# Narrow heads' state products in groups of steps, samples' outputs in one place, in a hybrid decoder step on 8 cores

### What is the reference?

```python
D_MODEL, SEQ, DEC_BATCH, DEC_SEQ = 1024, 1024, 8, 8
H_A, DK_A, DV_A = 4, 64, 128     # GLA
H_B, DK_B, DV_B = 4, 128, 128    # HGRN2
def step(S, xs):
    qi, ki, vi, bi = xs
    q_in = qi * jnp.exp(bi)
    k_in = ki * jnp.exp(-bi)
    att = jnp.where(mask, jnp.einsum('bhtk,bhsk->bhts', q_in, k_in), 0.0)
    o = jnp.einsum('bhtk,bhkv->bhtv', q_in, S) + jnp.einsum('bhts,bhsv->bhtv', att, vi)
    b_last = bi[:, :, -1:, :]
    S = jnp.exp(b_last[:, :, 0, :])[..., None] * S + jnp.einsum(
        'bhsk,bhsv->bhkv', ki * jnp.exp(b_last - bi), vi)
    return S, o
...
x = x + mixer(rmsnorm(x, g_mix), ...)          # h @ w_in, the heads, o @ w_o
x = x + (silu(h @ w1) * (h @ w3)) @ w2         # h = rmsnorm(x, g_ffn)
```

### What does the change do?

The wide and the narrow heads of a step are taken apart: `s_wide(i)` stands where `s_step(i)` stood, and `s_narrow(steps)` does the narrow heads of steps 0 to 2 behind `s_wide(2)`, of 3 and 4 behind the local state, of 5 and 6 behind `s_wide(6)`, and of 7 at the end. The narrow part of `m` gets four buffers (`ma`) instead of two, and `read_m` becomes two ScalarE instructions. A new semaphore `pe_n` counts narrow steps; the loads that overwrite an `S i`, and the reader of bank 5, wait on it. The local state's piece moves behind `s_wide(4)` and takes the wide heads first. The sample's output is made at one point of `m_tile(6)` instead of three points of `m_tile(6)` and `m_tile(7)`. The amount of matmul work is unchanged.

```diff
-        m = [at(XH + 4096 + KC * s, f"m{s}", [P, KC]) for s in range(2)]
+        mb = [at(XH + 4096 + HB * P * s, f"mb{s}", [P, HB * P]) for s in range(2)]
+        ma = [at(XH + 5120 + SA * P * s, f"ma{s}", [P, SA * P]) for s in range(4)]
...
             if kind == "S":
-                return pe_s, i + 1
+                return pe_n, i + 1
...
                 if i >= 2:
                     act.wait_ge(pe_s, i - 1)
-                flat = ps[:, 2 * (i % 2):2 * (i % 2) + 2, :].rearrange("p b n -> p (b n)")[:, 0:KC]
-                nc.scalar.activation(m[i % 2][:], flat, ACT.Copy,
-                                     scale=pv[:, V_GMIX + i:V_GMIX + i + 1]).then_inc(m_act, 1)
+                if i >= 4:
+                    act.wait_ge(pe_n, i - 3)
+                flat = ps[:, 2 * (i % 2):2 * (i % 2) + 2, :].rearrange("p b n -> p (b n)")
+                g = pv[:, V_GMIX + i:V_GMIX + i + 1]
+                own(nc.scalar.activation(ma[i % 4][:], flat[:, 0:SA * P], ACT.Copy, scale=g))
+                nc.scalar.activation(mb[i % 2][:], flat[:, SA * P:KC], ACT.Copy, scale=g).then_inc(m_act, 1)
...
-            dve.wait_ge(pe_s, KD)
+            dve.wait_ge(pe_n, KD)
...
-            def s_step(i):
+            def s_wide(i):
...
                 for h in range(HA, NH):
-                    mm(ps[:, 4, V * (h - HA):V * (h - HA + 1)], m[i % 2][:, P * (h - SA):P * (h - SA + 1)], w[:, V * h:V * (h + 1)],
-                       start=i == 0 and h == HA, stop=i == KD - 1, skip_group_check=True)
-                for h in range(HA):
-                    s, lo, kw = head_rows(h)
-                    last = mm(ps[lo:lo + kw, 5, V * s:V * (s + 1)], m[i % 2][:, P * s + lo:P * s + lo + kw], w[:, V * h:V * (h + 1)],
-                              start=i == 0 and s == 0, stop=i == KD - 1, skip_group_check=True)
+                    last = mm(ps[:, 4, V * (h - HA):V * (h - HA + 1)], mb[i % 2][:, P * (h - HA):P * (h - HA + 1)],
+                              w[:, V * h:V * (h + 1)], start=i == 0 and h == HA, stop=i == KD - 1, skip_group_check=True)
                 last.then_inc(pe_s, 1)
...
+            def s_narrow(steps):
+
+                for i in steps:
+                    w = raw_of(U["S", i])
+                    for h in range(HA):
+                        s, lo, kw = head_rows(h)
+                        last = mm(ps[lo:lo + kw, 5, V * s:V * (s + 1)], ma[i % 4][:, P * s + lo:P * s + lo + kw],
+                                  w[:, V * h:V * (h + 1)], start=i == 0 and s == 0, stop=i == KD - 1, skip_group_check=True)
+                    last.then_inc(pe_n, 1)
...
             for i in range(KD - 2):
                 m_tile(i)
-                piece(PIECES[i])
+                if PIECES[i] != "state_loc":
+                    piece(PIECES[i])
                 if i:
-                    s_step(i - 1)
-            m_tile(KD - 2, {3: lambda: piece("o_s", 0), 6: lambda: piece("o_s", 1)})
-            s_step(KD - 3)
-            m_tile(KD - 1, {2: lambda: piece("o_s", 2), 5: lambda: piece("state_s")})
-            s_step(KD - 2)
+                    s_wide(i - 1)
+                if i == 3:
+                    s_narrow(range(0, 3))
+                if PIECES[i] == "state_loc":
+                    piece("state_loc")
+                    s_narrow(range(3, 5))
+            m_tile(KD - 2, {4: lambda: piece("o_s")})
+            s_wide(KD - 3)
+            m_tile(KD - 1, {5: lambda: piece("state_s")})
+            s_wide(KD - 2)
+            s_narrow(range(KD - 3, KD - 1))
...
-            s_step(KD - 1)
+            s_wide(KD - 1)
+            s_narrow([KD - 1])
```

More of the change, by code:

```diff
@@ L317, in build @@
         pe_piece, ev_act, ev_dve = sem("pe_piece"), sem("ev_act"), sem("ev_dve")
-        pe_m, m_act, pe_s = sem("pe_m"), sem("m_act"), sem("pe_s")
+        pe_m, m_act, pe_s, pe_n = sem("pe_m"), sem("m_act"), sem("pe_s"), sem("pe_n")
         st_act, st_dve, st_end = sem("st_act"), sem("st_dve"), sem("st_end")
@@ L1509, in s_step, with piece @@
                 for h in range(HA, NH):
-                    mm(ps[:, 4, V * (h - HA):V * (h - HA + 1)], m[i % 2][:, P * (h - SA):P * (h - SA + 1)], w[:, V * h:V * (h + 1)],
-                       start=i == 0 and h == HA, stop=i == KD - 1, skip_group_check=True)
-                for h in range(HA):
-                    s, lo, kw = head_rows(h)
-                    last = mm(ps[lo:lo + kw, 5, V * s:V * (s + 1)], m[i % 2][:, P * s + lo:P * s + lo + kw], w[:, V * h:V * (h + 1)],
-                              start=i == 0 and s == 0, stop=i == KD - 1, skip_group_check=True)
-                last.then_inc(pe_s, 1)
[L1518 to L1526, removed]
+                    last = mm(ps[:, 4, V * (h - HA):V * (h - HA + 1)], mb[i % 2][:, P * (h - HA):P * (h - HA + 1)],
+                              w[:, V * h:V * (h + 1)], start=i == 0 and h == HA, stop=i == KD - 1, skip_group_check=True)
+                last.then_inc(pe_s, 1)
+            def s_narrow(steps):
[6 more added lines that the diff above has]
+                    last.then_inc(pe_n, 1)
+            def piece(name):
                 before = PIECES[:PC[name] - 1]
@@ L1564, in piece @@
                 elif name == "state_loc":
-                    for h in range(NH):
+                    for h in [*range(HA, NH), *range(HA)]:
                         s, lo, kw = head_rows(h)
@@ L1571, in piece @@
                     pe.wait_ge(s0_ld, 16)
-                    for h in range(NH):
+                    for n, h in enumerate([*range(HA, NH), *range(HA)]):
                         s, lo, kw = head_rows(h)
                         mm(ps[:, 6 + h % 2, ST * (h // 2):ST * (h // 2 + 1)], st_s[lo:lo + kw, s, :], qo[lo:lo + kw, h, BLK:],
-                           start=h < 2, stop=False, skip_group_check=True)
-                    return
+                           start=n < 2, stop=False, skip_group_check=True)
+                    for h in range(NH):
+                        rows = sample_rows(h)
+                        last = mm(ps[:, 6 + h % 2, ST * (h // 2):ST * (h // 2 + 1)], v_s[rows, h // 2, :], att_s[rows, h // 2, :],
+                                  start=False, stop=True, skip_group_check=True)
                 elif name == "state_s":
```

### What does the profiler show before the change?

How to read it: one execution, slowest core, us unless ns; L and a number is a source line. 1 busy time by engine, 2 the same in 40 slices (tenths; PEclk the granted TensorE clock), 3 DMA queues, 4 the chain that set the end, 5 groups by cost and what they waited for, 6 DMA issues and landing times.

```text
span 368.1 us, 6880 instructions; the slowest of 8 cores (367.0 to 368.1 us)
## 1 busy us (share of the span) xinstructions
PE 360.9 (98%) x3022; PEld 342.2 (93%) x3022; DVE 132.0 (36%) x255; ACT 120.3 (33%) x223; POOL 42.9 (12%) x62
## 2 busy tenths in 40 slices
PE   8999999999999999999999999999999999999994
PEld 6899999999999888888888989999999999999993
DVE  0874898968847021134102115111112111201113
ACT  1966959888754131211200063121000000010000
POOL 0000050003048900000000030140000000000010
PEclk9999999999999999999999999999999999999999
DMA  7997490302788507333203899789998888888201
GB/s 176 324 335 236 112 287 5 114 2 68 252 254 252 164 2 221 108 109 109 59 12 126 244 318 334 270 260 320 319 317 297 272 293 251 283 252 290 96 2 61
DMA packets 12430, 71.78 MB, mean 195 GB/s; under 512 B 1520, under 2 KB 2160, under 8 KB 5488
## 3 DMA queue, kind: packets, MB, share of 16 engines
q1 hardware_dynamic: 11952, 70.34, 60.7%
q0 software_dynamic: 160, 0.79, 0.5%
q10 hardware_dynamic: 288, 0.20, 0.2%
HBM read 69.98 MB, written 1.34 MB: 194 GB/s over the span
## 4 chain that ended last, share of the span: by engine, by line
PE 90%; DMA 6%; DVE 1%; ACT 1%; issue 0%; SPq 0%; DVEq 0%
PE ps L1658 22%; PE ps L1301 11%; PE ps L1675 11%; PE ps L1270 11%; PE ps L1271 10%; PE ps L1272 10%; PE ps L1630 4%; DMA raw<-in_R 3%; DMA raw<-in_A 3%; PE ps L1510 2%; PE ps L1514 1%; PE ps L1319 1%; PE ps L1349 1%; PE ps L1596 1%; PE ps L1330 0%; PE ps L1606 0%
## 5 line engine op out<-in xcount | busy, mean ns | idle before, releaser
L1658 PE MATMUL ps<-hx,raw 128*128 128x136 f32 x704 | 81.9, 279 | 0.0
L1658 PEld LDWEIGHTS ps<-hx,raw 128*128 128x128 f32 x704 | 81.7, 190 | 0.0
L1270 PE MATMUL ps<-x_hi,res_hi 128*128 128x256 f32 x144 | 41.7, 290 | 0.4 <-DVE res_lo L862 0.4
L1301 PE MATMUL ps<-hl,raw 128*128 128x136 f32 x352 | 42.0, 280 | 0.0
L1301 PEld LDWEIGHTS ps<-hl,raw 128*128 128x128 f32 x352 | 41.2, 190 | 0.2 <-issue 0.2
L1675 PE MATMUL ps<-hid,raw 128*128 128x136 f32 x352 | 40.9, 279 | 0.0
L1675 PEld LDWEIGHTS ps<-hid,raw 128*128 128x128 f32 x352 | 40.8, 190 | 0.0
L1271 PE MATMUL ps<-x_lo,res_hi 128*128 128x256 f32 x144 | 40.7, 283 | 0.0
L1272 PE MATMUL ps<-x_hi,res_lo 128*128 128x256 f32 x144 | 40.7, 283 | 0.0
L1270 PE MATMUL ps<-kt_hi,t_hi 128*128 128x512 f32 x112 | 39.0, 348 | 0.0
L1271 PE MATMUL ps<-kt_lo,t_hi 128*128 128x512 f32 x112 | 37.9, 338 | 0.0
(11 more groups left out here) (255 smaller groups left out, 485.1 us busy)
## 6 DMA issues: line engine op xcount, KB each, us to landing
raw<-in_F SPq DMA_DIRECT2D x22, 1024.0 KB, 8.9
raw<-in_D SPq DMA_DIRECT2D x8, 1024.0 KB, 6.7
raw<-in_V SPq DMA_DIRECT2D x4, 1024.0 KB, 6.4
raw<-in_S SPq DMA_DIRECT2D x8, 512.0 KB, 4.9
raw<-in_G SPq DMA_DIRECT2D x4, 1024.0 KB, 8.0
raw<-in_O SPq DMA_DIRECT2D x4, 1024.0 KB, 15.3
raw<-in_T SPq DMA_DIRECT2D x8, 448.0 KB, 5.4
raw<-in_R SPq DMA_DIRECT2D x3, 1024.0 KB, 12.5
```

Source lines behind the costliest of these rows:

```text
L1270: mm(out, a_hi, b_hi, start=first, stop=False, skip_group_check=shared)
L1301: last = mm(tile_ps(name, t), w[:, k, P * t:P * (t + 1)], acts[:, k, :], start=k == 0, stop=k == KD - 1)
L1658: last = mm(ps[:, bank + 2 * e + t, 0:N], w[:, k, P * t:P * (t + 1)], hx[:, k], start=k == 0, stop=k == KD - 1)
```

### How long did it take before?

| | |
|---|---|
| measured, median of 3 | 369.54 us (369.37 to 371.9) |
| profiled execution, slowest core | 368.1 us (other cores from 367.0) |
| TensorE matmuls busy | 360.9 us, 98% of the span |
| VectorE, ScalarE, GpSimd busy | 36%, 33%, 12% |
| TensorE on the chain that ended last | 90% (DMA 6%) |
| granted TensorE clock, mean of the cores | 0.995 to 0.998 |
| 352 matmul records on `hl` (136 columns) | 42.0 us busy |
| loads T, S, G: size, median time from issue to landing | 448 KB 5.4 us, 512 KB 4.9 us, 1,024 KB 8.0 us |

### Did it help?

Run time went up by 3.2%.

The changed kernel took 381.95 us (median of 4 runs, 381.05 to 382.25) beside 369.95 us for the kernel before (369.37 to 371.9, 4 runs). The ratio is 1.0317, with a 95% interval of 1.0294 to 1.0341: slower by 3.2%. The profiled execution of it took 380.2 us on its slowest core (core 6) and 376.0 us on its fastest, where the cores before lay between 367.0 and 368.1 us.

The account below looks back on a forecast made before the run. The prediction took TensorE to bound the kernel, so that any wait adds its full length. From 369.5 us it added 10.6 for T4's delay, took off 1 for seams and added 2 for the clock: 381 us, range 377 to 385.

Parts of the forecast that it names:

- main step: Load queue: S3 waits for step 0's narrow heads, holding G1 and T4 behind it; m_tile(4) starts 10.6 us later.
- the prediction's other case: Load queue: T4's copy not really held, enough of the queue runs ahead, only seams count; 368.5 us; chance within 1% 0.05.
- The length of the pause: Ahead of m_tile(4): S0 free about 156.3 us, T4 issued 157.2, landed 166.4, split 168.2; start 10.6 us later.
- The later slices: Loads after T4: T5 to T7 should be in time, T7 some 10 us ahead; G2 has about 13 us of work ahead.
- The clock behind the pause: TensorE after waiting for T4: the clock may have fallen to its lower level, costing 2 us more.
- The seams between wide and narrow products: TensorE's switches between wide and narrow heads: half of sixteen gone and the sample's output in one place save about 1 us.

### Why was the prediction right, and where its terms were not?

The prediction gave 381 us (377 to 385), and the kernel took 381.95 us. Its main step held, two of its smaller terms were mis-sized, and one was missing; that the sum came so near is in part luck.

**The main cause: a load that waits holds back the loads behind it.** The input slices reach TensorE through one queue of loads issued in order. The weights' rows S3 overwrite those of step 0, and the change frees these only when step 0's narrow heads are done, two tiles later: SyncE waited 38.5 us for the narrow products before it issued S3. The gate weights G1 and the slice T4 overwrite nothing that is still in use, but stand behind S3, so T4 went out at 156.75 us instead of 138.77 us, and TensorE, which had never paused there, stood still for 11.75 us ahead of the tile that reads T4. With only the order of the loads changed, so that T4 no longer stands behind S3, the changed kernel took 369.15 us: 12.8 us of the 381.95 us are gone. With only the longer hold put into the kernel before, it took 386.03 us beside 370.36 us. So the prediction's other case, that T4 would not really be held and only the seams would count, did not come.

**The length of the pause.** The prediction took the release of the buffer at 156.3 us, 9.2 us from T4's issue to its landing and 1.8 us of split, and so expected the tile to start at 168.2 us. It started at 168.48 us on the slowest core. The release came 0.4 us earlier than taken and the landing took 9.9 us. What stands between the held load and T4 counts too: with G1 moved behind the last of the weights' rows the changed kernel took 379.11 us. On the eight cores of the changed kernel the pause was 9.0 to 11.7 us.

The Trainium skill, DMA: Bandwidth & Descriptors, section "Anatomy of one DMA — SWDGE (gpsimd) path", says that the DMA engines themselves wait for no semaphore, since the issuing sequencer does that before it dispatches. The trace of these loads, which SyncE issues, agrees: SyncE waited 38.5 us before it issued S3, and once S3 had gone out at 155.90 us, six more loads followed by 160.2 us.

**The later slices** were in time, as expected: T5 to T7 and the gate weights G2 cost no wait on TensorE. T7, expected to go out some 10 us ahead of its use, went out at 190.98 us, 12.3 us ahead of the first matmul of its tile (203.26 us).

**The clock behind the pause, forecast at 2 us, cost 1.3.** From the first matmul of the late tile to the next piece it took 8.83 us (168.48 to 177.31 us) where the same tile took 7.54 us before (157.56 to 165.10 us). The granted clock was 0.51 for 2.9 us and then full. The prediction carried over the cost of the slow start of the kernel, where TensorE kept the slow pace for longer: there the records of the first matmuls start 0.43 us apart from 1.7 to 5.1 us and 0.22 us apart from then on.

The Trainium skill, TensorE: Matmul & The Clock Gate, section "HAM oscillation — how this bites in real kernels", describes this case: TensorE that has stood waiting for a load comes back at half its clock. The trace agrees: behind the pause records of 512 columns start 0.43 us apart, and 0.23 us apart once the granted clock is full.

**The seams between wide and narrow products, forecast at 1 us, were worth 2.4.** From the turning of the values, behind the first tile, to the first gate product, the kernel before takes 78.31 us (127.16 to 205.47 us). With the loads in the new order and the sample's output at three points, that is with the narrow heads in groups and the local state moved, the same stretch is 76.46 us (128.00 to 204.46 us on core 3), 1.85 us less; with the output in one place as well it is 75.94 us (126.57 to 202.51 us on core 0, where the clock stays up), 0.52 us less again. These stretches come from different cores of different executions; taken on one core, as below, it is 2.3 us. The prediction priced a seam at 0.1 us from the one longer record behind it. A whole step shows more: from the start of its wide products to the next tile it took 1.57 us before (155.99 to 157.56 us); now the wide products take 0.81 us (136.06 to 136.87 us) and a narrow step in the group of three 1.53/3 = 0.51 us, together 1.32 us.

**A term that was missing: a second fall of the clock, 1.6 us.** On cores 0 and 6 of the changed kernel, the two slowest, the clock falls once more behind the sample's output, which is now one run of 32 records of 8 columns. TensorE on core 6:

```profile
195.22 1.50 PE L1576 MATMUL ps<-qo,st_s 128*128 128x8 f32 x16
196.65 1.06 PE L1580 MATMUL ps<-att_s,v_s 8*128 8x8 f32 x16
...
198.91 0.63 PE L1274 MATMUL ps<-kt_hi,t_hi 128*128 128x512 f32 x1
...
202.45 1.05 PE L1514 MATMUL ps<-raw,mb 128*128 128x128 f32 x8
```

and on core 3:

```profile
196.75 1.06 PE L1580 MATMUL ps<-att_s,v_s 8*128 8x8 f32 x16
...
200.99 1.06 PE L1514 MATMUL ps<-raw,mb 128*128 128x128 f32 x8
```

The granted clock of 190 to 205 us is 0.89 on core 6 and 1.00 on core 3, and from the last small products to the next wide ones core 6 takes 5.80 us and core 3 4.24 us: 1.56 us more. With the loads in the new order, putting the output back at three points brought the granted clock to 1.00 on all eight cores from 175 to 205 us.

Together, on the slowest core: 11.75 + 1.29 + 1.56 - 2.37 = 12.2 us. Taken directly, from the turning of the values to the first gate product this core needs 90.61 us (126.98 to 217.59 us), 12.3 us more than the 78.31 us before (which leaves 2.3 us for the seams), and the spans differ by 380.2 - 368.1 = 12.1 us. The prediction added 10.6 us of later start of the tile and 2 us of clock and took off 1 us of seams, 11.6 us in all. In the same terms the start came 10.9 us later (168.48 instead of 157.56 us), the clock cost 1.3 us, the second fall 1.6 us, and the seams gave back 1.5 us; the other 0.8 us of them lies ahead of the pause, where it only made TensorE wait longer. So the sum came near because its errors partly cancelled: the missing 1.6 us and 0.3 us of later start stand against 0.7 us too much for the clock and 0.5 us too little for the seams.

Three things stay open. Why the second fall hits two cores in the changed kernel and four with the loads rearranged, while their instructions are the same, no run shows. With G1 moved behind the last of the weights' rows, the pause was 5.7 to 5.9 us on one core of each neighbouring pair and 8.1 to 9.2 us on the other, the one that started its loads later; what makes the second core wait longer for the same loads no run shows either. And the time with the output at three points (368.48 us) lies under that with it in one place (369.15 us) by no more than the intervals allow; it is the traces that tell the two apart.

### What carries over to other kernels?

Before a buffer's last reader is moved later, look up which load overwrites that buffer and everything that is issued behind it in the same queue; loads that need no buffer of the moved work belong ahead of the one that does. With the loads in such an order the same regrouping was a gain of 0.3% instead of a loss of 3.2%, and of 0.5% with the sample's output left at three points. Very small matmuls that are gathered into one run save their seams, but look at the granted clock behind them on every core.

### What did the hardware show that was not expected?

- TensorE's clock fell though TensorE was never idle: behind 2.4 us of records of 8 columns it ran at the lower level for about 3 us, on some cores only (with the loads in the new order, granted clock 0.89 over 15 us on four of eight, 1.00 on the others). The same products at three points did not do it on any core.
- The time that a late load takes differed by core: with the same instructions the pause ahead of one tile was 9.0 to 11.7 us in the changed kernel and 9.5 to 14.5 us with only the longer hold put into the kernel before. When 1 MB less stood ahead of the slice, it was 5.7 to 5.9 us on one core of each neighbouring pair and 8.1 to 9.2 us on the other, the one that started its loads later. Since the slowest core counts, such a pause costs its worst case.
